# A two-layer hybrid trunk on eight cores: weight casts, output weights and first decays moved, second layer's weights in pieces of 256 columns

## What was changed

Five things move. The load of the first output weights comes right behind the first input weights, in four pieces of 256 columns, and no longer in step 1. The casts of the second layer's weights are issued behind the wait for the transpose of the next tile's xT, and no longer beside the transposes of keys. All loads of the second layer's weights are cut into pieces of 256 columns. In step 0 the attention scores, the decays and their exponentials come ahead of the values and output gates on TensorE and ScalarE. `qk_prev(g, 0)` comes behind the last `tokens_out`.

```diff
+        PIECES = [dict({n: 1 for n in GROUPS}, o=4), dict({n: GROUPS[n][1] // 256 for n in GROUPS}, o=4)]
 # pe (every wait on d_w[l][name] now counts 16 * PIECES[l][name])
-                if m >= 0:
+                if m >= 1:
                     qk_cur(m, 1)
...
                     tokens_out(g, 8, CZA + 512, 512, p_za)
+                    if g == 0:
+                        qk_cur(g, 0)
+                        qk_cur(g, 1)
...
                     tokens_out(g, 11, CZH, 512, p_zh)
+                    tokens_out(g, 12, CZH + 512, 512, p_zh)
                     if later(g):
                         qk_prev(g, 0)
-                    tokens_out(g, 12, CZH + 512, 512, p_zh)
...
-                elif g < N:
-                    qk_cur(g, 0)
-                    if later(g):
-                        qk_prev(g, 1)
-                else:
+                elif m >= 0:
 # act
-                if g < N:
+                def values_and_output_gates():
                     for h in range(2):
                         e.wait_ge(p_v, 2 * g + h + 1)
...
+                if 0 < g < N:
+                    values_and_output_gates()
                 if g < N:
                     if later(g):
                         weights_prev(0)
...
                     decays(1)
                     weights_cur(1)
+                if g == 0:
+                    values_and_output_gates()
 # pool
+            def out_weights(l, src):
+                for c0 in range(0, D, 256):
+                    e.dma_start(out=Wout[:, :, c0:c0 + 256], in_=src[:, c0:c0 + 256].rearrange("(c p) n -> p c n", p=128)).then_inc(d_w[l]["o"], 16)
             def weights(name, done, n):
                 c0, w = GROUPS[name]
                 e.wait_ge(done, n * NT)
-                e.dma_start(out=Win[:, :, c0:c0 + w], in_=w2[:, c0:c0 + w].rearrange("(c p) n -> p c n", p=128)).then_inc(d_w[1][name], 16)
+                for c in range(c0, c0 + w, 256):
+                    e.dma_start(out=Win[:, :, c:c + 256], in_=w2[:, c:c + 256].rearrange("(c p) n -> p c n", p=128)).then_inc(d_w[1][name], 16)
...
                 cast_in(name, Win[:, :, c0:c0 + n], d_w[0][name])
+            out_weights(0, w_out[0])
...
-                if g == 1:
-                    e.wait_ge(d_xT, 16 * 2)
-                    e.dma_start(out=Wout[:], in_=w_out[0].rearrange("(c p) n -> p c n", p=128)).then_inc(d_w[0]["o"], 16)
...
-                if g < NT - 1 and NL > 1:        # ahead of the loads of za
-                    per = -(-24 // (NT - 2))
-                    for k in range(max(0, (g - 1) * per), min(24, g * per)):
-                        ...
                 if m == NT - 1 and NL > 1:
                     e.wait_ge(p_y, 2 * NT)
-                    e.dma_start(out=Wout[:], in_=wo2.rearrange("(c p) n -> p c n", p=128)).then_inc(d_w[1]["o"], 16)
+                    out_weights(1, wo2)
+                if g < NT - 1 and NL > 1:        # the same casts
+                    e.wait_ge(d_xT, 16 * (g + 2))
+                    per = -(-24 // (NT - 2))
+                    for k in range(max(0, (g - 1) * per), min(24, g * per)):
+                        ...
                 if g < N:
                     queries(g, 0)
                     queries(g, 1)
```

More of the change, by code:

```diff
@@ L355, in pe @@
                     if new:
-                        e.wait_ge(d_w[l]["f"], 16)
+                        e.wait_ge(d_w[l]["f"], 16 * PIECES[l]["f"])
                     channels_out(g, 0, CF, p_f)
-                if m >= 0:
+                if m >= 1:
                     qk_cur(m, 1)
@@ L362, in pe @@
                     if new:
-                        e.wait_ge(d_w[l]["q"], 16)
+                        e.wait_ge(d_w[l]["q"], 16 * PIECES[l]["q"])
                     channels_out(g, 2, CQ, p_q)
@@ L373, in pe @@
                     if new:
-                        e.wait_ge(d_w[l]["qa"], 16)
+                        e.wait_ge(d_w[l]["qa"], 16 * PIECES[l]["qa"])
                     tokens_out(g, 4, CQA, 512, p_qa)
@@ L377, in pe @@
                     if new:
-                        e.wait_ge(d_w[l]["kv"], 16)
+                        e.wait_ge(d_w[l]["kv"], 16 * PIECES[l]["kv"])
                     tokens_out(g, 6, CKV, 256, p_kv)
@@ L384, in pe @@
                     if new:
-                        e.wait_ge(d_w[l]["za"], 16)
+                        e.wait_ge(d_w[l]["za"], 16 * PIECES[l]["za"])
                     tokens_out(g, 7, CZA, 512, p_za)
@@ L391, in pe @@
                     tokens_out(g, 8, CZA + 512, 512, p_za)
+                    if g == 0:
+                        qk_cur(g, 0)
+                        qk_cur(g, 1)
                     if new:
-                        e.wait_ge(d_w[l]["v"], 16)
+                        e.wait_ge(d_w[l]["v"], 16 * PIECES[l]["v"])
                     tokens_out(g, 9, CV, 512, p_v)
@@ L396, in pe @@
                     if new:
-                        e.wait_ge(d_w[l]["zh"], 16)
+                        e.wait_ge(d_w[l]["zh"], 16 * PIECES[l]["zh"])
                     tokens_out(g, 11, CZH, 512, p_zh)
+                    tokens_out(g, 12, CZH + 512, 512, p_zh)
                     if later(g):
                         qk_prev(g, 0)
-                    tokens_out(g, 12, CZH + 512, 512, p_zh)
                 if m >= 0:
@@ L544, in fold_out @@
             def fold_out(l):
-                e.wait_ge(d_w[l]["o"], 16)
+                e.wait_ge(d_w[l]["o"], 16 * PIECES[l]["o"])
                 for c in range(8):
@@ L841, in pool @@
                     weights("kv", p_kv, 1)
-                if g < NT - 1 and NL > 1:
-                    per = -(-24 // (NT - 2))
-                    for k in range(max(0, (g - 1) * per), min(24, g * per)):
[L846 to L850, removed]
                 if last:
@@ L864, in pool @@
                     e.wait_ge(p_y, 2 * NT)
-                    e.dma_start(out=Wout[:], in_=wo2.rearrange("(c p) n -> p c n", p=128)).then_inc(d_w[1]["o"], 16)
+                    out_weights(1, wo2)
[3 more added lines that the diff above has]
+                    for k in range(max(0, (g - 1) * per), min(24, g * per)):
+                        if k < 16:
+                            e.dma_start(out=w2[k * 64:(k + 1) * 64, :], in_=w_in[1, k * 64:(k + 1) * 64, :]).then_inc(d_cast, 16)
+                        else:
+                            r = slice((k - 16) * 256, (k - 15) * 256)
+                            e.dma_start(out=wo2[r, :], in_=w_out[1, r, :]).then_inc(d_cast, 16)
                 if g < N:
```

## The program it belongs to

```python
proj = jnp.einsum('bsd,de->bse', h, w_in)          # 1024 -> 6400 columns
q_h, f_h, i_h, z_h, q_a, k_a, v_a, z_a = jnp.split(proj, SPLIT_POINTS, axis=-1)
o_h = hgrn2(q_h, f_h, i_h, lb)                     # 8 heads, 128x128 state, decays from f_h
o_h = rms_norm(o_h, g_head).reshape(B, S, HG_WIDTH) * jax.nn.silu(z_h)
o_a = sliding_window_attention(q_a, k_a, v_a, sinks) * jax.nn.silu(z_a)   # 16 heads of 64, window 128
y = jnp.einsum('bse,ed->bsd', jnp.concatenate([o_h, o_a], axis=-1), w_out)
return x + rms_norm(y, g_post)
```

## Where the time went without the edit

| | before |
|---|---|
| time, median of 3 runs | 2458.53 us (2454.97 to 2464.14) |
| time of the profiled execution | 2465.3 us |
| its span, slowest core (3); all cores | 2463.7 us; 2440.6 to 2463.7 us |
| busy share PE, DVE, ACT, POOL | 91%, 65%, 55%, 40% |
| granted TensorE clock, core 3 | 0.955 |
| PE's waits for OhT, 160 to 350 us and 350 to 1200 us | 11.1 us in 3, 52.7 us in 18 |
| `Win<-w` (second layer's loads) | 6 of 2048 KB, 15.6 us each to landing |
| `Win<-w_in` (first layer's loads) | 60.6 us each to landing |
| `Wout<-w_out` | 4096 KB, 36.1 us to landing |

### Its profile

How to read it: one execution, slowest core, us unless ns; L and a number is a source line. 1 busy time by engine, 2 the same in 40 slices (tenths; PEclk the granted TensorE clock), 3 DMA queues, 4 the chain that set the end, 5 groups by cost and what they waited for, 6 DMA issues and landing times.

```text
span 2463.7 us, 66704 instructions; the slowest of 8 cores (2440.6 to 2463.7 us)
## 1 busy us (share of the span) xinstructions
PE 2235.9 (91%) x19856; PEld 1323.6 (54%) x19856; DVE 1613.7 (65%) x4488; ACT 1361.2 (55%) x2804; POOL 974.8 (40%) x1639
## 2 busy tenths in 40 slices
PE   2569999898988999999997899999999999999996
PEld 1234555455554555655564555566556665566653
DVE  0245566666766766777765776777777777677776
ACT  1234546455564565566554565566655666556663
POOL 1124343434433434434452344444444444444443
PEclk9778789999999999999998999999999999999998
DMA  9774435555454345353457544333433333434332
GB/s 163 120 121 83 99 83 110 98 95 117 83 108 95 90 107 102 85 103 90 92 144 224 144 96 93 82 80 95 90 99 74 88 94 90 98 71 89 97 82 75
DMA packets 409726, 249.40 MB, mean 101 GB/s; under 512 B 370080, under 2 KB 371232, under 8 KB 408736
## 3 DMA queue, kind: packets, MB, share of 16 engines
q1 hardware_dynamic: 394656, 193.23, 35.4%
q0 software_dynamic: 14720, 51.91, 11.2%
HBM read 158.03 MB, written 50.86 MB: 85 GB/s over the span
## 4 chain that ended last, share of the span: by engine, by line
PE 69%; DMA 13%; issue 5%; DVE 4%; POOL 4%; ACT 2%; SPq 1%; another core or an unknown queue 1%; DVEq 0%; POOLq 0%; ACTq 0%
PE R L254 26%; PE R L262 18%; PE R L344 16%; DMA OhT<-O 8%; DMA qaT<-xn 2%; PE M L286 2%; DMA Wout<-w_out 1%; PE M L301 1%; PE M L273 1%; PE M L303 1%; DMA xT<-xn 1%; PE M L314 1%; SPq L199 1%; POOL rsh L831 1%
## 5 line engine op out<-in xcount | busy, mean ns | idle before, releaser
L254 PE MATMUL R<-Win,xT 128*128 128x512 bf16 (+1 forms) x4608 | 1010.1, 375 | 28.1 <-DMA Win<-w_in 28.1
L254 PEld LDWEIGHTS R<-Win,xT 128*128 128x128 bf16 x4608 | 441.5, 99 | 511.6 <-issue 97.4
L262 PE MATMUL R<-xT,Win 128*128 128x128 bf16 x8192 | 497.4, 221 | 45.8 <-DMA xT<-xn 42.8
L262 PEld LDWEIGHTS R<-xT,Win 128*128 128x128 bf16 x8192 | 467.9, 99 | 64.7 <-issue 63.2
L763 POOL TENSOR_TENSOR qt<-qs,Qb 128x256 bf16<-128x256 f32 x128 | 87.8, 686 | 716.8 <-ACT Qb L518 716.7
L344 PE MATMUL R<-Wout,OhT 128*128 128x512 bf16 x1024 | 274.8, 406 | 79.3 <-DMA OhT<-O 79.3
L344 PE MATMUL R<-Wout,OaT 128*128 128x512 bf16 x1024 | 253.4, 392 | 11.7 <-DVE Wout L548 11.7
L648 DVE TENSOR_TENSOR_SCAN Gb<-scm,Gb 128x520 f32<-128x520 bf16 x128 | 159.0, 1242 | 150.3 <-ACT Gb L507 150.3
L606 DVE TENSOR_TENSOR PTr<-PTr,prv 128x512 bf16<-128x512 bf16 x240 | 96.0, 421 | 226.3 <-ACT PTr L493 222.5
L473 ACT ACTIVATE Qb<-M 128x512 f32<-128x512 f32 x128 | 76.4, 597 | 257.1 <-PE M L329 242.2
L344 PEld LDWEIGHTS R<-Wout,OhT 128*128 128x128 bf16 x1024 | 98.1, 102 | 219.1 <-issue 131.1
(11 more groups left out here) (93 smaller groups left out, 3432.8 us busy)
## 6 DMA issues: line engine op xcount, KB each, us to landing
xt<-x SPq DMA_DIRECT2D x64, 512.0 KB, 4.3
xr<-x SPq DMA_DIRECT2D x64, 512.0 KB, 3.7
x<-xr SPq DMA_DIRECT2D x32, 512.0 KB, 3.2
out<-xr SPq DMA_DIRECT2D x32, 512.0 KB, 3.1
w<-w_in POOLq DMA_DIRECT2D x16, 800.0 KB, 8.9
Win<-w_in POOLq DMA_DIRECT2D x6, 2048.0 KB, 60.6
Win<-w POOLq DMA_DIRECT2D x6, 2048.0 KB, 15.6
Wout<-w_out POOLq DMA_DIRECT2D x1, 4096.0 KB, 36.1
```

The lines of the kernel that those rows point to most:

```text
L254: mm = e.matmul(P_[:, 0:n], lhsT=xT[:, c, :], rhs=Win[:, c, c0:c0 + n], start=(c == 0), stop=(c == 7))
L262: mm = e.matmul(P_[:, a * 128:(a + 1) * 128], lhsT=Win[:, c, c0 + a * 128:c0 + (a + 1) * 128], rhs=xT[:, c, :], start=(c == 0), stop=(c == 7))
```

## Timing with the edit

The edit saved 4.9% of the run time.

| | before | after |
|---|---|---|
| time, undisturbed executions | 2454.97 to 2474.03 us | 2340.65, 2341.67, 2346.76 us |
| ratio, with its 95% interval | | 0.9513 [0.9462, 0.9565] |
| time and span of the profiled execution | 2465.3, 2463.7 us | 2346.76, 2345.2 us |
| median over the eight cores' spans | 2450.7 us | 2331.5 us |
| busy share PE, DVE, ACT, POOL | 91, 65, 55, 40% | 93, 69, 58, 42% |

The kernel got 4.9% faster, about 120 us; 71 us were forecast. The median of all four timed executions is 2394.25 us, because two of them fell into a state in which one die ran at a lower clock; the ratio compares undisturbed executions.

The account below looks back on a forecast made before the run. TensorE, busy for 91% of the span, was taken to set the pace, with gains only from gaps between its matmuls. 56 + 9 + 4 + 2 = 71 us off 2458.5 gave 2387 us, range 2366 to 2416.

Parts of the forecast that it names:

- the casts' term: Steps casting the second layer's weights, 160 to 1200 us: 56 of TensorE's 63.8 us of waits for OhT go.
- the 8 us that it took off for contention with the loads of x: Same steps: of 63.8 us of waits only 56 us counted, the rest going to new contention with loads of x.
- the move of qk_prev: Behind the last projection, qk_prev takes 4 us of the 12.5 us that remain of qaT's waits.
- the start: Steps 0 and 1: early Wout removes waits of 15.8 and 8.6 us, delays xT about 15 us; net 9 us.
- the turn of the layers: Pieces of 256 columns let some transposes through sooner but add 18 GpSimd issues of about 0.95 us; 2 us gained.
- The way to a slower kernel: Second layer's loads: 512-byte rows halve the rate, adding 94 us, ending about 2481 us; slower by over 0.5%: 0.03.

## Review

### Why the direction was right and the size too small

**What made the kernel faster.** The main cause is the casts' new place. With the casts alone put back beside the keys' transpose, the kernel took 2426.1 us instead of 2341.7: 84 of about 120 us. Beside the keys' transpose, which stands ahead of that of the HGRN gates (OhT), a cast, whose DMA takes 8.0 us to land, made OhT's transpose land in 7.7 us instead of 3.1, and TensorE, which had nothing else next in its order, stood. Behind xT's transpose no transpose follows for some 15 us, and the cast costs TensorE nothing: steps with a cast now take 33.8 us like those without. The Trainium skill says in "DMA: Bandwidth & Descriptors", section "Queues, rings and completion order", that each DMA engine takes turns between the queues that have work for it. Longer landings of whatever is in flight beside a cast agree with that, first OhT's and now xr's (6.8 us for 3.8).

**Step of the prediction: the casts' term, 56 us.** The mechanism was right, and this term was mis-sized; it measured 84. Two faults add up. The first is that it took TensorE's waits for OhT (63.8 us) as the whole price and put the slower matmuls behind each wait at nothing. With the casts put back, core 1 lost 90.1 us in steps 2 to 24, of which some 67 us were waits and 24 us were matmuls that ran slower, 112.3 ns for 108.8, at a mean granted clock of 0.97. That the gaps do this was shown where nothing is cast. With the transpose of OhT done three times in each step of the second layer, gaps of 5.2 us took the clock from 1.00 to 0.92 and cost 7.3 us each; with it done twice, gaps of 2.1 us left it at 0.99 and cost 2.4. The casts' gaps, 3.1 us, cost 3.9 (90.1 by 23 steps). The Trainium skill says in "TensorE: Matmul & The Clock Gate", section "HAM oscillation — how this bites in real kernels", that a wait for a DMA between bursts sends the array back to its half clock and that the next burst starts at it. The trace agrees for the gaps of 5.2 us, where each of core 1's 29 steps held a stretch at the lower clock; at 2.1 us only 7 of the 29 did. The profile before had the sign: on core 3 it showed a clock of 0.97 from 500 to 1000 us and 1.00 in the second layer from 1600 us on. The second fault is the 8 us that it took off for contention with the loads of x. The contention came (5.4 and 6.8 us to landing) but reached no wait of TensorE.

**Step: the move of qk_prev, 4 us from the waits for qaT.** This was the wrong mechanism. qk_prev computes the attention scores against the previous tile's keys. With it alone put back ahead of the last projection, the cores' median span rose by 27 us and every step of either layer from 33.7 to 34.2 us. What the move frees is the last projection, which ends one qk_prev earlier; ScalarE's last gate, the exponentials behind it and VectorE's masks follow, and the wait for a mask of pv, the product of the masked weights with the values, is gone. That wait shows as about 0.3 us in each step; between the projections on either side of pv 0.41 us went, of the 0.51 us per step. The waits for qaT alone would have given little: of the 12.5 us that the prediction drew on, 5.4 stood in the turn of the layers and the other 7.1 in nine single waits. On core 1 of the kernel before that wait for masks was 7.0 us in 24 times from 1340 to 2270 us, which is easily passed over, but nearly every step has one, and there are 64 steps.

**Step: the start, 9 us.** It gave 17.1. The early load of the output weights behaved as forecast: with it made late again, step 0 was 14 us shorter (the prediction said 15) and step 1 25 us longer, 20.4 us of it a wait for the folded output weights. So the early load is worth about 12 us. The new order of step 0 was given nothing in the sum. The wait of 5.1 us for the first masks went with it, and the remaining 4 to 5 us are put down to it by difference; no run shows it alone.

**Step: the turn of the layers, 2 us gained.** It had the wrong sign: steps 30 to 33 got 11.8 us longer. The price of an issue on GpSimd was in the prediction, 0.95 us, and was judged harmless. With the second layer's weights loaded in whole groups again the kernel took 2327.9 us, 14 us less, and these steps 8.6 us less. The pieces issued ahead of the rotations of the queries hold GpSimd for 7.3 us instead of 1.9, the rotations start 5 us later, and TensorE's wait for the rotated queries (qaT) on core 0 is 5.2 us for 2.2. The other 3 us of the turn are open.

**The way to a slower kernel,** half the rate by rows of 512 bytes at a cost of 94 us, did not come; on core 0 the loads moved 297 GB/s in pieces and 363 in whole groups, a fifth less and not half. Pieces cost 14 us in all. The one run changed the number of issues and the length of the rows together, so how these 14 us divide between the issuing engine and the rate is not shown.

Summed by medians of the cores' spans: 88 for the casts, 27 for qk_prev, 10 for the early load and 4 for step 0's order, less 16 for the pieces, is 113 us. By the same measure the whole change is 111 us against the executions of the kernel before that were timed beside the experiments (2440 us) and 121 against its profiled one (2451 us). So the parts account for the whole as closely as the kernel before is known.

### What to carry to other kernels

Put a bulk transfer where no transfer that the bottleneck waits for is in flight, and price a gap in TensorE's work by its length plus, where the clock falls, the matmuls that run slower after it, read from a stretch at full clock beside one below it. Look for waits of tenths of a microsecond that come in every step: their count makes their price, and the timeline around one can show more than its idle time (0.40 us for 0.24 here). Before cutting one DMA into many, count the issues and look at what the issuing engine owes others in that step.

### What was unexpected in the hardware

- A gap's cost is not in proportion to its length: 2.4 us per step for 2.1, 3.9 for 3.1 and 7.3 for 5.2, with clocks of 0.99, 0.97 and 0.92. It comes in jumps: among the steps with the short gaps those at full clock cost 2.0 us for a gap of 2.0, and those with a stretch at the lower clock 3.8 for 2.6.
- An issue from GpSimd of 512 KB takes about as long as one of 2048 KB (7.27 us for eight, 1.80 us for two), and on core 0 landed in 14.6 us against 14.9, with more of them under way at once. 25 issues took 22.3 us and 7 took 6.4.
